# Zeros for the residual's sums ahead of the up product, and a down product that waits for its rows in three parts

## What was changed

The zeros get a function of their own, which the feed-forward block calls ahead of the up product; the call in the down product is dropped. Where TensorE waited once for all 22 rows, each chunk of the first tile now waits for the rows that it reads: 8, 16 and 22. In the short convolution's output product the wait for all 8 rows becomes one wait per row, in the first tile.

```diff
+        def no_squares(act, ph):
+
+            act.wait_ge(s_squ, squ0(ph.res))
+            act.activation(sq[:, 1], con[:, 0:T], ACT.Copy, scale=0.0).then_inc(s_sq, 1)
+
-        def res_act(act, ph, per, g=None, place=None, lead=None):
+        def res_act(act, ph, per, g=None, place=None, lead=None, opened=False):
             r = ph.res
-            act.wait_ge(s_squ, squ0(r))
-            act.activation(sq[:, 1], con[:, 0:T], ACT.Copy, scale=0.0).then_inc(s_sq, 1)
+            if not opened:
+                no_squares(act, ph)
             for i in rounds(act, 2, ph, place is not None or lead is not None):
...
-        def res_pe(pe, ph, per, rh, rl, ready, row_ready=None, g=None, place=None, lead=None, before_sums=None):
+        def res_pe(pe, ph, per, rh, rl, ready, row_ready=None, g=None, place=None, lead=None, before_sums=None, part_ready=None):
...
                     for e, (k0, nk) in enumerate(parts):
+                        if part_ready is not None and j == 0:
+                            pe.wait_ge(part_ready[0], part_ready[1] + k0 + nk)
                         chunk_mm(pe, ph.c0 + per * j + e, ph.n0 + j, rh, rl, k0, nk, e == 0, e == per - 1,
                                  i, 4 * per, 4, row_ready if j == 0 else None, used, lead if opens else None)
...
                 if kind == "c":
                     rows_pe(pe, plan[layer, "in"], n_norm[layer, "mix"], raw_norm[layer, "mix"], 12)
-                    res_pe(pe, plan[layer, "out"], 1, hh, hl,
-                           (s_hl, conv0[layer, "in"] + KD), g=norm_behind(layer, "out"))
+                    res_pe(pe, plan[layer, "out"], 1, hh, hl, None, (s_hl, conv0[layer, "in"] + 1),
+                           norm_behind(layer, "out"))
                 rows_pe(pe, plan[layer, "up"], n_norm[layer, "ffn"], raw_norm[layer, "ffn"], 4)
-                res_pe(pe, plan[layer, "down"], len(down_chunks()), hh, hl,
-                       (s_hl, conv0[layer, "up"] + KF), g=norm_behind(layer, "down"))
+                res_pe(pe, plan[layer, "down"], len(down_chunks()), hh, hl, None,
+                       g=norm_behind(layer, "down"), part_ready=(s_hl, conv0[layer, "up"]))
...
                 norm_act(act, n_norm[layer, "ffn"], rstd)
+                no_squares(act, plan[layer, "down"])
                 up_act(act, layer)
                 history_out(act, layer, "up", O["conv_ffn"][layer])
-                res_act(act, plan[layer, "down"], len(down_chunks()), norm_behind(layer, "down"))
+                res_act(act, plan[layer, "down"], len(down_chunks()), norm_behind(layer, "down"), opened=True)
```

## The program it belongs to

```python
def rmsnorm(x, g):
    y = xf * lax.rsqrt(jnp.mean(xf * xf, axis=-1, keepdims=True) + RMS_EPS)
    return y * g

def conv_ffn(xn, buf, w_up, conv_w, conv_b, w_down):      # D = 1024, D_FF = 2816
    u = xn @ w_up
    gate, val = u[..., 0:D_FF], u[..., D_FF:]
    gate_c, new_buf = causal_dwconv(gate, buf, conv_w)
    h = jax.nn.silu(gate_c + conv_b) * val
    return h @ w_down, new_buf
...
xp = xp + yp                                              # the mixer's residual
fp, fb1 = conv_ffn(rmsnorm(xp, norm_ffn_g[i]), ...)
xp = xp + fp
```

## The kernel as it stood

| | before |
|---|---|
| median of 3 runs | 3803.13 us (3798.8 to 3804.16) |
| profiled execution | 3803.17 us, span 3801.3 us |
| TensorE matmul busy | 3598.1 us, 95% of the span |
| TensorE weight load busy | 3367.6 us, 89% |
| VectorE busy | 1830.8 us, 48% |
| ScalarE busy | 1403.5 us, 37% |
| GpSimd busy | 424.3 us, 11% |
| mean granted TensorE clock | 0.975 |

### Its profile

How to read it: one execution, slowest core, us unless ns; L and a number is a source line. 1 busy time by engine, 2 the same in 40 slices (tenths; PEclk the granted TensorE clock), 3 DMA queues, 4 the chain that set the end, 5 groups by cost and what they waited for, 6 DMA issues and landing times.

```text
span 3801.3 us, 95974 instructions
## 1 busy us (share of the span) xinstructions
PE 3598.1 (95%) x41213; PEld 3367.6 (89%) x41213; DVE 1830.8 (48%) x2739; ACT 1403.5 (37%) x2390; POOL 424.3 (11%) x570
## 2 busy tenths in 40 slices
PE   6979989999999989899999999999798899999999
PEld 5968888999999955699999999999798787899999
DVE  3465544555245644355533445552435655455532
ACT  2345542444222533244422224442234454244421
POOL 0012211111000000011100101110000332211100
PEclk8989989999999999999999999999899899999999
DMA  3210001222222378422222222222222000122222
GB/s 121 73 45 4 4 25 67 83 83 84 79 83 80 115 281 301 162 82 81 83 86 84 84 73 85 79 81 86 87 73 67 14 4 26 38 80 83 83 81 80
DMA packets 95940, 314.75 MB, mean 83 GB/s; under 512 B 18946, under 2 KB 20226, under 8 KB 94866
## 3 DMA queue, kind: packets, MB, share of 16 engines
q1 hardware_dynamic: 87410, 285.25, 22.5%
q10 hardware_dynamic: 8224, 24.88, 1.7%
HBM read 297.30 MB, written 12.79 MB: 82 GB/s over the span
## 4 chain that ended last, share of the span: by engine, by line
PE 88%; DVE 6%; ACT 3%; issue 2%; DMA 0%; POOL 0%; ACTq 0%; SPq 0%; DVEq 0%; POOLq 0%
PE ps L408 22%; PE ps L410 22%; PE ps L409 22%; PE ps L1342 6%; DVE xt L764 2%; PE ps L538 2%; DVE xl L758 1%; PE ps L904 1%; PE ps L461 1%; PE ps L1421 1%; PE ps L1911 1%; PE ps L1512 1%; PE ps L2010 1%; PE ps L1946 1%; PE ps L1966 1%
## 5 line engine op out<-in xcount | busy, mean ns | idle before, releaser
L408 PE MATMUL ps<-xh,wh 128*128 128x288 f32 x4720 | 1418.5, 301 | 67.6 <-DVE xl L758 66.8
L409 PE MATMUL ps<-xl,wh 128*128 128x288 f32 x4720 | 1397.4, 296 | 0.0
L410 PE MATMUL ps<-xh,wl 128*128 128x288 f32 x4720 | 1392.5, 295 | 0.0
L408 PEld LDWEIGHTS ps<-xh,wh 128*128 128x128 f32 x4720 | 889.1, 188 | 83.0 <-issue 51.2
L383 ACT ACTIVATE wh<-raw 128x1024 fp32r<-128x1024 f32 x415 | 439.2, 1058 | 1249.4 <-PE ps L410 1241.2
L410 PEld LDWEIGHTS ps<-xh,wl 128*128 128x128 f32 x4720 | 893.5, 189 | 0.0
L409 PEld LDWEIGHTS ps<-xl,wh 128*128 128x128 f32 x4720 | 891.6, 189 | 2.0
L390 DVE TENSOR_TENSOR wl<-raw,wh 128x1024 fp32r<-128x1024 f32 x415 | 508.3, 1225 | 611.1 <-ACT wh L383 608.5
L408 PE MATMUL ps<-hh,wh 128*128 128x288 f32 x1536 | 464.5, 302 | 0.0
L410 PE MATMUL ps<-hh,wl 128*128 128x288 f32 x1536 | 457.0, 298 | 0.0
L409 PE MATMUL ps<-hl,wh 128*128 128x288 f32 x1536 | 450.0, 293 | 0.0
(11 more groups left out here) (333 smaller groups left out, 4870.7 us busy)
## 6 DMA issues: line engine op xcount, KB each, us to landing
raw<-in_w SPq DMA_DIRECT2D x415, 512.0 KB, 3.4
kp<-in_cache_k SPq DMA_DIRECT2D x64, 512.0 KB, 5.7
vp<-in_cache_v SPq DMA_DIRECT2D x64, 512.0 KB, 5.8
rkv<-in_wkv ACTq DMA_DIRECT2D x2, 2048.0 KB, 10.0
out_wkvs<-rkv ACTq DMA_DIRECT2D x2, 2048.0 KB, 7.2
x<-in_x ACTq DMA_DIRECT2D x1, 2304.0 KB, 13.0
out_k<-qk ACTq DMA_DIRECT2D x1, 2304.0 KB, 7.0
out_v<-vg ACTq DMA_DIRECT2D x1, 2304.0 KB, 13.0
```

Source lines behind the costliest of these rows:

```text
L408: pe.matmul(out, w_h, rhs_h, start=(first and k == 0), stop=False)
L409: pe.matmul(out, w_h, rhs_l, start=False, stop=False)
L410: mm = pe.matmul(out, w_l, rhs_h, start=False, stop=(last and k == nk - 1))
```

## Timing with the edit

About level: a run takes 0.31% less time than it did.

The changed kernel took 3790.31 us (median of 8 runs, 3780.96 to 3796.07) beside 3802.39 us for the kernel before (8 runs, 3798.80 to 3804.16). The ratio is 0.9969, with a 95% interval of 0.9960 to 0.9978: faster by 11.8 us, 8.4 to 15.2 us. The profiled execution took 3794.43 us with a span of 3792.6 us and a mean granted clock of 0.978.

The account below looks back on a forecast made before the run. TensorE was taken to bound the kernel at the joins of up and down products. From 3803.1 us, 9.3 for idle time and 3 for clock dips came off, 0.7 for code entry was added: 3791.5 us, range 3787 to 3797.

Parts of the forecast that it names:

- the whole 9.3 us: At the four joins of up and down products: TensorE's idle time for the zeros, 2.3 us each, all gained.
- the row wait: In the down product's first tile: the wait for the last row moves to the third chunk, some 13 us on.
- The clock echo: Behind two of four joins: the granted clock dips after idle time, 1.5 us each; 3 us gained without it.
- Code entry: Entering new code, which the wait hid before: about 0.7 us taken off the gain.
- the rival in which the early zeros delay it by 0.7 us: Up products 0.7 us later, loop entry 1.5 us a join, dips stay: about 3802.6 us; within 0.2% had 0.14.
- Those finer waits: In the short convolution's output product: they gain little, since the sums still come after its last row.

## Review

### Why the prediction was right

The forecast was 3791.5 us, 11.6 us less than before; the median is 3790.3 us, and the ratio gives 11.8 us less (8.4 to 15.2). The mechanism was right: TensorE's idle time at the four joins goes when nothing holds the sums and the first down chunk. That the number came within 0.2 us is partly luck, since its terms missed by more, in both directions.

**The main cause.** At each of four joins of up and down products, TensorE stood idle for about 2.4 us although the first down chunk had its weights and its eight rows. Two waits held it there in series: for zeros that ScalarE wrote behind the last row and that the sums of squares ahead of the chunk needed, and for that last row itself. The change removes both, and the first down chunk follows the up product without a gap. From the last rounding of weights in the up product to the first one in the down product, a join without a clock dip took 9.99 and 9.96 us before and 7.32 us after: 2.64 to 2.67 us each, 10.6 us for four, within the 8.4 to 15.2 us measured.

**Which part brings it.** The forecast put the whole 9.3 us down to the zeros and gave the row wait no price, only saying that it moves to the third chunk. Neither part brings it alone. With the zeros early and one wait for all 22 rows, 9.3 us of waits for the last low row took the place of the zeros' 9.3 us, and the kernel took 3802.4 us against 3798.1 (ratio 1.0013, 1.0004 to 1.0022). With the rows in parts and the zeros late, the waits were those of before, and so was the time (ratio 1.0000, 0.9991 to 1.0009). The profile puts idle time down to the wait at which the engine stands; a second wait behind it, which has run out by the time it is reached, shows nowhere: before, in the last layer, the zeros let the sums start at 3643.93, the last low row ended at 3644.65 and the first down chunk began at 3644.80. The forecast held because the change took away both.

**The size of the idle time.** It was read as 2.3 us a join; the joins gave 2.64 to 2.67. Part of the difference is in how idle time is counted. A product's record lasts 0.29 us, though the next starts 0.13 us after it. In layer 1 the last up product started at 1923.45 and the sums at 1926.05, 2.60 us later where 0.13 would do: 2.47 us lost, while the wait says 2.30. The rest, some 0.2 us, lies between the start of the sums and the end of the chunk: the first down chunk began 1.07 us after the sums in that layer before, and 0.76 us after the change.

**The clock echo.** The forecast added 3 us for dips of the granted clock behind two of four joins. The mechanism exists: before, the clock behind the last join was 0.50, 1.2 GHz, for a stretch of 2 us and partly so beside it, and the chunk there took 1.5 us longer; after the change it was 1.00 at all four joins. With the zeros 2 us later, an idle time of 4.3 us, all four joins had a dip. The size is not settled. With the same idle time of 2.3 us, the kernel with late zeros and rows in parts had no dip in four joins. Ahead of the short convolution's output product TensorE waits 2.3 us for its zeros in every kernel measured, and five of the six profiled executions had a dip there. Filling the idle time with throwaway products, which left no dip at the four joins, gained nothing (ratio 1.0001, 0.9992 to 1.0010), so if the filling itself is free, the dips cost an execution less than 3.0 us on average; yet it raised the mean granted clock of the runs from 0.9773 to 0.9786. What the measured gain leaves for them beside 10.6 us is 1.2 us, and the interval of 3.4 us to either side covers none as well as 3 us. The two dips were counted in one execution, and 3 us is the most that the times of the filled kernel allow. The Trainium skill's page "TensorE: Matmul & The Clock Gate", section "What's actually happening", has the gate know two rates, half and full, and puts idle or cold at the half rate. The traces agree in the levels, 0.50 and 1.00, and in the four dips behind 4.3 us; behind 2.3 us they show a dip at some joins and none at others.

**Code entry.** The 0.7 us taken off for entering new code came from no row, and it was not there: after the change the sums start 0.13 us behind the last up product's start, at all four joins. A cost of this kind may show only behind a wait: with the zeros early and one wait for all rows, the first down chunk began 0.33 to 0.35 us after the last low row's end in layers 0 to 2, where the down product is a loop, and 0.05 us after it in layer 3, where it is not. After the change the chunk began 0.75 or 0.76 us behind the start of the sums in all four layers. So the forecast had 1.3 us too little for the idle time and took 0.7 us too much off; both made it too small. An echo that was about 1.8 us too large, going by what the measured gain leaves for it, made up for them.

**The zeros ahead of the up product** cost nothing that shows. From the join of layer 1 to that of layer 2, which holds a whole up product with the early zeros, the two kernels took 641.86 and 641.88 us. The up product itself took 278.48 us from its first product's start to its last one's in all four layers of both executions, so the rival in which the early zeros delay it by 0.7 us did not come about. The same stretch holds the output product with a wait per row: TensorE waited 2.3 us for the zeros there before and after, a dip followed in both, and from the last rounding of weights before it to the next one it took 13.81 and 13.84 us. Those finer waits brought nothing, as forecast.

**What stays open.** Why an idle time of 2.3 us is followed by a dip at some joins and not at others, and why all four had one when 2.4 us of idle time came behind the sums. Why the kernel with the idle time filled was not faster although its granted clock was higher. Also what made stretches outside the joins differ by 1 to 4 us between the two profiled executions.

### What to carry to other kernels

When an engine that bounds the kernel waits at a seam, list every wait that it passes there and when each would end alone, not only the one that the profile names; two that end nearly together must go together. A helper value that depends on nothing, like zeros for an accumulation, belongs ahead of the long stage, off the tail of the engine that makes its last row. And a wait for a whole tensor is better split along the order in which it is read: here the last low row was ready at 3639.98 and the third chunk, the only one to ask for it, began at 3650.47, 10.5 us later.

### What the runs showed of the hardware

The granted clock fell to 0.50 for about 3 us behind idle stretches as short as 2.3 us, after some 280 us of unbroken work. It did so behind two of four such joins in one execution and none of four in another, behind all four when 2.1 to 2.4 us of idle time came behind the four short matmuls of the sums, behind all four when the idle time was 4.3 us, and behind none of eight where TensorE was kept busy. A dip cost 1.5 us at a join. Stretches that hold the RWKV mixers, whose code is unchanged, differed by 2 to 4 us between two executions, so gains of a few us are better read at the place of the change and confirmed by many runs.
